# Gates of z by tanh per block on ScalarE and two GpSimd operations, in place of SiLU per tile

## What was changed

ScalarE evicts each Z block with a factor of 0.5 and then computes the tanh of the block into one of two buffers. GpSimd multiplies the tanh by the halved block and adds the halved block to it: with h = z/2, h tanh(h) + h is SiLU(z). The samples' 16 columns get an add of their own. The SiLU calls at a chunk's end are gone; VectorE's multiplication by the gate waits for GpSimd. GpSimd also issues the weight loads of the later Z jobs, now one after the last block of each tile, in place of two after each chunk's scaling; the loads of the jobs S stand behind its last gate in its program.

```diff
--- before.py
+++ after.py
@@ -151,7 +151,7 @@
         pe_smp, act_smp, dve_smp = sig("pe_smp"), sig("act_smp"), sig("dve_smp")
         pe_sum, act_sq = sig("pe_sum"), sig("act_sq")
         act_gate, dve_gate = sig("act_gate"), sig("dve_gate")
-        act_z, dve_z = sig("act_z"), sig("dve_z")
+        act_z, dve_z, pool_z = sig("act_z"), sig("dve_z"), sig("pool_z")
         act_zn, dve_zn, pe_zn = sig("act_zn"), sig("dve_zn"), sig("pe_zn")
         act_norm, dve_norm, pe_norm = sig("act_norm"), sig("dve_norm"), sig("pe_norm")
         pe_out, act_out, dve_out = sig("pe_out"), sig("act_out"), sig("dve_out")
@@ -236,6 +236,7 @@
         sxp = smp_f[:, 0:384].rearrange("p (a b) -> p a b", a=24)
         decx, dtx, xdts, ysT = [smp_f[:, 384 + 256 * i:640 + 256 * i].rearrange("p (a b) -> p a b", a=16) for i in range(4)]
         yg_s = smp_f[:, 1408:1920].rearrange("p (q a b) -> p q a b", q=2, a=16)
+        ztanh = [gi[:, 1024:1728].bitcast(F32), smp_f[:, 1408:1760]]
         sacc = smp_f[:, 1920:2048].rearrange("p (a b) -> p a b", a=2)
         ps = E(nc.psum_tensor("ps", [128, 4096], F32))
 
@@ -992,24 +993,37 @@
 
 
         def z_copy_act(e, n):
             j, kind, c0, c1, bk = BLOCKS[n]
             i = JOBS[j][1]
+            zr = zraw[i % 2][:, c0:c1]
             e.wait_ge(*pe_mm.at(n))
             if i >= 2 and c0 == 0:
-                e.wait_ge(*act_z.at("sample", i - 2))
-            e.copy(out=zraw[i % 2][:, c0:c1], in_=bank(bk)[:, 0:c1 - c0]).then_inc(*act_ev(n))
-
-        def z_silu_act(e, i):
-            e.wait_ge(*act_ev.at(OF_JOB[JZ + i][2]))
-            if i == 14:
+                e.wait_ge(*pool_z.at(OF_JOB[j - 2][2]))
+            e.activation(out=zr, in_=bank(bk)[:, 0:c1 - c0], func=AF.Copy, scale=0.5).then_inc(*act_ev(n))
+            e.wait_ge(*act_ev.at(n))
+            if n - OF_JOB[JZ][0] >= 2:
+                e.wait_ge(*pool_z.at(n - 2))
+            e.activation(out=ztanh[n % 2][:, 0:c1 - c0], in_=zr, func=AF.Tanh).then_inc(*act_z("tanh", n))
+        def z_gate_pool(e, n):
+            j, kind, c0, c1, bk = BLOCKS[n]
+            i = JOBS[j][1]
+            lo = max(c0, OWN0)
+            e.wait_ge(*act_z.at("tanh", n))
+            if n == OF_JOB[JZ][0]:
+                e.wait_ge(*dve_conv.at("tap", JZ - 1, 2))
+            elif i == 14 and c0 == 0:
                 e.wait_ge(*d_scr.at())
-            if i < 2:
-                e.wait_ge(*dve_conv.at("tap", JZ - 1, 2))
-            e.activation(out=zt[i], in_=zraw[i % 2][:, OWN0:NE], func=AF.Silu).then_inc(*act_z("silu", i))
-            e.activation(out=szs[:, i, :], in_=zraw[i % 2][:, 0:16], func=AF.Silu).then_inc(*act_z("sample", i))
+            th, zr = ztanh[n % 2][:, 0:c1 - c0], zraw[i % 2][:, c0:c1]
+            e.tensor_tensor(out=th, in0=th, in1=zr, op=ALU.mult).then_inc(*pool_z("product", n))
+            e.wait_ge(*pool_z.at("product", n))
+            if c0 == 0:
+                e.tensor_tensor(out=szs[:, i, :], in0=th[:, 0:16], in1=zr[:, 0:16], op=ALU.add).then_inc(*pool_z("sample", i))
+            e.tensor_tensor(out=zt[i][:, lo - OWN0:c1 - OWN0], in0=th[:, lo - c0:], in1=zr[:, lo - c0:], op=ALU.add).then_inc(*pool_z(n))
 
         def z_gate_dve(e, i):
-            e.wait_ge(*act_z.at("silu", i))
+            e.wait_ge(*pool_z.at(OF_JOB[JZ + i][2]))
             e.tensor_tensor(out=post[i][:, OWN0:NE], in0=post[i][:, OWN0:NE], in1=zt[i], op=ALU.mult).then_inc(*dve_z(i))
 
 
@@ -1469,28 +1483,17 @@
                     e.wait_ge(*dve_dt.at("dta", "O", 1))
                     e.activation(out=dtS[:, 1, :], in_=dtS[:, 1, :], func=AF.Exp).then_inc(*act_smp("da"))
             gate = iter(range(OF_JOB[JZ][0], OF_JOB[JS][0]))
-            copied, gated = 0, 0
             for _ in range(Z_FIRST - 2):
                 z_copy_act(e, next(gate))
-                copied += 1
             conv_silu_act(e, JZ - 1)
             bc_act(e)
             for _ in range(2):
                 z_copy_act(e, next(gate))
-                copied += 1
             sconv_act(e, 1)
             for i in range(-1, 8):
                 for part, _ in enumerate(ssd_act(e, i)):
                     for _ in range(Z_PARTS.get((i, part), 0)):
                         z_copy_act(e, next(gate))
-                        copied += 1
-                    if i < 0 and part == 0:
-                        z_silu_act(e, 0)
-                        z_silu_act(e, 1)
-                        gated = 2
-                while gated < copied // 3:
-                    z_silu_act(e, gated)
-                    gated += 1
             fin_act(e)
             steps = smp_steps_act(e)
             for j in range(JS, JS + 64):
@@ -1603,11 +1606,15 @@
                 if j == 2:
                     e.wait_ge(*act_hn.at("square", 5))
                 w_pool(e, j)
+            gate = iter(range(OF_JOB[JZ][0], OF_JOB[JS][0]))
             for i in range(-1, 8):
                 ssd_pool(e, i)
-                if 0 <= i < 6:
-                    w_pool(e, JZ + 4 + 2 * i)
-                    w_pool(e, JZ + 5 + 2 * i)
+                for _ in range((Z_FIRST if i < 0 else 0) + sum(Z_PARTS.get((i, part), 0) for part in range(6))):
+                    n = next(gate)
+                    j = BLOCKS[n][0]
+                    z_gate_pool(e, n)
+                    if n == OF_JOB[j][2] and j + 4 < JS:
+                        w_pool(e, j + 4)
             for j in range(JS, JS + 64):
                 w_pool(e, j)
                 if JS + 40 <= j < JS + 56 and j % 2 == 0:
```

## The computation

```python
z_ssd, xbc, dt_raw, z_sc, b_sc, c_sc, h_sc = jnp.split(hn @ w_in, SPLITS, axis=-1)
...
y, new_state = ssd_chunked(xs, dt, a, bm, cm)          # prompt
y, new_state = ssd_recurrent(xs, dt, a, bm, cm, state) # samples
...
y = y.reshape(b, t, D_SSD) * jax.nn.silu(z_ssd.astype(jnp.float32))
y_ssd = rmsnorm(y, ssd_norm_w)
...
out = jnp.concatenate([y_ssd, y_sc], axis=-1) @ w_out
```

## The kernel as it stood

| what | value |
| --- | --- |
| time, median of 3 runs | 1449.51 us (1447.92 to 1450.92) |
| time of the profiled execution, span of its slowest core | 1447.04 us, 1445.5 us |
| busy in the span: PE, DVE, ACT, POOL | 1337.2, 825.2, 625.6, 107.0 us |
| chain that ended last: PE, DVE, DMA, ACT | 73%, 8%, 7%, 5% |
| busy from 520 to 550 us (30 us): PE, DVE, ACT, POOL | 26.80, 19.68, 19.33, 4.69 us |
| eviction of a Z block (L1000), 48 times | 459 ns mean |
| SiLU of a tile's own columns (L1008), 16 times | 1050 ns mean |
| GpSimd's scaling of the state, 128x2048 f32 (L872) | 3615 ns mean |
| landing of a weight tile, issue to end (median) | 7.3 us |
| TensorE begins the jobs S | 671.86 us |

### Profiler output for the unedited kernel

One profiled execution on the slowest core, in us unless ns is written; L12 is line 12 of the kernel. 1 busy time (PEld: TensorE's weight loads), 2 busy tenths in 40 slices (PEclk: granted clock), 3 DMA queues, 4 the chain that ended last, 5 costly groups with the idle time before them and its releaser, 6 DMA issues.

```text
span 1445.5 us, 25256 instructions; the slowest of 8 cores (1431.6 to 1445.5 us)
## 1 busy us (share of the span) xinstructions
PE 1337.2 (93%) x8918; PEld 795.4 (55%) x8918; DVE 825.2 (57%) x1782; ACT 625.6 (43%) x1269; POOL 107.0 (7%) x153
## 2 busy tenths in 40 slices
PE   1799999999998888888999899999999998999996
PEld 1465555666665555544656566665666643444442
DVE  4457785555556665665367986655756265211217
ACT  4468774475545577573455334433443110000004
POOL 0100000000011121120000000000110000000000
PEclk9889999999999999999999999999999999999999
DMA  9846543434122113106558789989997558222225
GB/s 260 172 106 139 119 89 64 74 59 79 43 45 46 30 31 59 30 10 130 113 113 163 146 182 173 199 167 176 201 186 159 117 117 237 59 58 58 59 58 237
DMA packets 72303, 164.98 MB, mean 114 GB/s; under 512 B 4042, under 2 KB 39242, under 8 KB 66804
## 3 DMA queue, kind: packets, MB, share of 16 engines
q0 software_dynamic: 20160, 81.93, 34.8%
q1 hardware_dynamic: 51648, 81.05, 19.2%
q10 hardware_dynamic: 372, 0.38, 0.1%
HBM read 218.48 MB, written 27.32 MB: 170 GB/s over the span
## 4 chain that ended last, share of the span: by engine, by line
PE 73%; DVE 8%; DMA 7%; ACT 5%; issue 4%; SPq 0%; DVEq 0%; ACTq 0%
PE ps L464 51%; PE ps L1295 14%; DMA s_Sf<-scr 2%; DMA s_big<-xs 2%; DMA s_Sf<-xs 2%; ACT s_gi L782 1%; DMA s_post<-sssm 1%; DVE s_post L829 1%; DVE s_gi L844 1%; DMA ssm_smp<-s_post 1%; PE ps L338 1%; PE ps L679 1%; DVE s_post L986 1%; ACT s_Sb L1364 1%; DVE s_Sf L864 1%
## 5 line engine op out<-in xcount | busy, mean ns | idle before, releaser
L464 PE MATMUL ps<-s_big,s_Wp 128*128 128x352 bf16 x4992 | 777.5, 316 | 8.4 <-DVE s_tsb L1150 5.0
L464 PEld LDWEIGHTS ps<-s_big,s_Wp 128*128 128x128 bf16 x4992 | 490.6, 99 | 275.2 <-issue 10.3
L531 DVE SCALAR_TENSOR_TENSOR s_big<-s_big,s_cvec 128x1040 f32<-128x1040 f32 (+1 forms) x132 | 173.2, 1312 | 50.7 <-ACT s_big L505 40.9
L464 PE MATMUL ps<-s_post,s_Wp 128*128 128x512 bf16 x640 | 146.6, 389 | 2.6 <-DVE s_ss L312 2.6
L986 DVE SCALAR_TENSOR_TENSOR s_post<-s_Sf,s_smp_f,s_post 128x128 f32<-128x128 f32 x256 | 88.9, 347 | 79.2 <-DMA s_Sf<-scr 39.6
L443 POOL DMA_DIRECT2D s_Wp<-w_cols x124 | 66.0, 534 | 862.2 <-PE ps L464 825.1
L1295 PE MATMUL ps<-s_Wp,s_gi 128*128 128x512 bf16 x512 | 112.9, 383 | 5.4 <-DVE s_gi L1083 5.4
L1295 PE MATMUL ps<-s_Wp,s_post 128*128 128x512 bf16 x512 | 111.5, 379 | 0.0
L464 PEld LDWEIGHTS ps<-s_post,s_Wp 128*128 128x128 bf16 x640 | 62.9, 100 | 77.6 <-issue 9.8
L1364 ACT ACTIVATE s_Sb<-s_big 128x2048 bf16<-128x2048 f32 x6 | 11.5, 1911 | 205.6 <-DVE s_big L1330 205.6
L975 ACT ACTIVATE s_post<-s_post,s_smp_f 128x128 f32<-128x128 f32 x256 | 86.5, 391 | 25.9 <-DMA s_post<-sssm 18.7
(11 more groups left out here) (231 smaller groups left out, 1281.9 us busy)
## 6 DMA issues: line engine op xcount, KB each, us to landing
s_Wp<-w_cols POOLq DMA_DIRECT2D x124, 512.0 KB, 7.3
ssm_smp<-s_post SPq DMA_DIRECT2D x16, 1024.0 KB, 11.2
s_Wp<-w_out POOLq DMA_DIRECT2D x7, 2048.0 KB, 13.5
s_gi<-xs SPq DMA_DIRECT2D x12, 1024.0 KB, 8.7
s_Sf<-scr SPq DMA_DIRECT2D x16, 512.0 KB, 13.8
s_big<-xs SPq DMA_DIRECT2D x6, 1024.0 KB, 23.9
y_own<-s_big SPq DMA_DIRECT2D x6, 1024.0 KB, 3.9
s_Sf<-xs SPq DMA_DIRECT2D x2, 1024.0 KB, 15.1
```

What stands on the lines that cost most here:

```text
L464: ins = e.matmul(bank(bk)[:, 0:c1 - c0], lhsT=Wslot[s][:, kt, :], rhs=src[:, kt, c0:c1], start=(kt == 0), stop=(kt == 15))
L531: e.scalar_tensor_tensor(out=acc[rb][:, lo:hi], in0=raw[rb][:, i + lo:i + hi], scalar=cw(i, ct), in1=acc[rb][:, lo:hi], op0=ALU.mult, op1= ...
```

## Forecast, written ahead of the run

TensorE was taken as the bound between 430 and 672 us, though not without gaps. A gain of 11 us less 3 and 5 us given back made 3 us faster: 1446.5 us, range 1438 to 1457 us.

## Measured

The edit hardly moved the run time (+0.49%).

| what | value |
| --- | --- |
| time after, median | 1456.77 us |
| time before, median of the executions beside it | 1449.41 us |
| ratio after to before | 1.0049, 95% interval 1.0034 to 1.0063 |
| time of the profiled execution after, span of its slowest core | 1457.91 us, 1456.4 us |
| busy in that span: PE, DVE, ACT, POOL | 1332.9, 850.7, 613.7, 210.1 us |

The forecast was 1446.5 us and faster; the kernel became about 7 us slower.

The account below looks back on a forecast made before the run.

Parts of the forecast that it names:

- The middle: Heads of the SSD chunks: exponentials start about 3.5 us earlier, TensorE's wait for them vanishes; gain 11 us.
- The start: Ahead of the first chunk: third tanh waits for GpSimd's first gate, SiLU and tanh alternate with table loads; loss about 3 us.
- The end: Next stage's first weights, issued after GpSimd's last gate, land some 7.3 us later and state loads compete; loss about 5 us.
- The forecast's way to a slower time: Next stage's weights fall behind state loads, 12 us stall, half the middle gain lost: 1459 us; slower overall had 0.32.

## Review

### Why the prediction was wrong

The main cause of the loss: GpSimd issued the first weight loads of the next stage (the jobs S) only behind its last gate, and on three of the eight cores VectorE held that gate up, so that TensorE stood still for 18.9 to 19.5 us where it had not waited for a weight before. The time is that of the slowest core. With VectorE held back and nothing else changed, the kernel went from 1.0049 to 0.9983 of the time before.

- **The middle.** The gain was forecast from TensorE's wait for ScalarE's exponentials (11.2 us), which should vanish once table loads and SiLUs left the head of each chunk. The mechanism was right: the wait fell to 2.0 us, 16 table loads of 1283 ns became one, and the stretch of the chunks went from 206.4 to 197.6 us on the median core (204.8 to 208.6 before, 195.5 to 198.6 after). Forecast 11 us, measured about 9.
- **The start.** A loss of 3 us was forecast, from SiLU and tanh each loading a table and from the third tanh waiting for GpSimd's first gate. Measured: 2 us more to the first exponential (23.05 against 21.1). The tables had no part in it: no load stood between SiLU and tanh. The wait for GpSimd was there, 2.63 us.
- **The end: the step that failed.** The forecast put it at 5 us, with GpSimd's last gate taken to run unhindered and the first tile landing 7.3 us after its issue. It gave no time to VectorE's multiplications by the gates, which run just then. From the last state sum of the chunks to the first matmul of the next stage the kernel before took 8.1 us. After the change five cores took 10.1 to 12.6 us, 2 to 4.5 us more: for them the forecast is about right, and they reached the next stage 1 to 5 us earlier than the median core before, counted from the first Z eviction. Three cores took 24.8 to 25.7 us, 17 us more. For core 1, one of these, the sum against the median core before is 2.0 - 8.4 + 17.6 = 11 us slower.
- **What made 17 out of 5.** On those three cores GpSimd's last product took 5.55 to 5.90 us in place of 0.93, while VectorE ran its multiplications of two bf16 tiles, some 0.68 us each, without a gap. The loads left 10.8 us after the last state sum, not 4.5 as on the other five, and behind the first loads of the samples' states; the first tile then took 13.8 to 14.7 us to land, not 5.5 to 8.0. With VectorE's multiplications held until the last gate, the product took 0.93 us on every core and TensorE waited at most 7.8 us. That the state loads ahead are what slows the tile is read from the order on the cores; it was not tried by itself.
- **The place of the loads, and not the gates on GpSimd.** The old kernel with nothing but the late loads was slower too, 1.0041 (1.0015 to 1.0066). With the new gates and the first three loads put back early, TensorE's wait was gone on every core, although the long product still came on several, and the next stage began at 655.8 to 661.7 us against 665.7 to 671.7. Cores at the usual clock then had a median span of 1426.6 us against 1438.5 before. The whole kernel did not get faster by it, 1.0120 of the time before (1.0079 to 1.0162): in each of its executions some cores had a lower granted clock in the next stage, 0.81 for some 160 us where the trace has it. Why is open.
- **The forecast's way to a slower time.** It named the weights falling behind the state loads, with 1459 us, and was right in that. That 1459 is close to the measured 1456.77 us is in part luck: the stall cost 17 us and not 12, and the other half of the reason, half the middle gain lost to GpSimd and VectorE meeting on operands, did not come. They did meet in the chunks (VectorE's products of decay and mask went from a mean of 691 ns to 1290 ns), and it cost next to nothing there: TensorE's wait for what uses them was 0.3 to 0.4 us in the whole stretch. It cost where GpSimd was ahead of a load that TensorE needed.
- **The slowest core.** The forecast added up one core's terms, and the time is that of the slowest of eight: what three cores of eight lose is a loss, whatever the other five gain. In the profiled execution the slowest one, 1456.4 us, owes part of it to the later wait of 13.0 us behind a load of the samples' states; the next one took 1448.4 us. Whether the late start brought that wait on is open; the kernel with the early loads had one of 9.7 us of the same kind on one core, so it can come without it.

### What to carry to other kernels

An engine that issues DMAs is a queue: work put on it delays every load that stands behind that work in its program. Here the later issue alone cost TensorE a wait of 3.6 to 5.8 us; where the issue slipped so far that another queue's loads got ahead, the wait was 19 us. When work moves to GpSimd, look first at which DMA issues come behind it and whether they can stand ahead of it. When GpSimd holds something that the next stage needs, a VectorE that has nothing urgent may be better held back: here that took the kernel from 1.0049 to 0.9983 of the time before.

### What the runs showed of the hardware that was not expected

In these traces GpSimd's and VectorE's operations on two SBUF tiles hold each other up for whole instructions, in either direction. VectorE behind GpSimd, in a chunk of the kernel after (core 2; VectorE, then GpSimd):

```profile
539.47 4.12 DVE L823 TENSOR_TENSOR s_gi<-s_gi 128x1024 bf16<-128x1024 bf16 x1 [0.21 <-ACT s_gi L783]
```

```profile
538.52 3.63 POOL L873 TENSOR_TENSOR s_Sf<-s_Sf,s_tsb 128x2048 f32<-128x2048 f32 x1
542.10 0.93 POOL L1019 TENSOR_TENSOR s_gi<-s_gi 128x352 f32<-128x352 f32 x1
```

An operation that took 0.69 us in the kernel before took 4.12 us and ended 0.6 us after GpSimd's two, whose times (3.63 and 0.93 us) are those they have elsewhere (3.62 and 0.93). The Trainium skill, "SBUF — State Buffer", section "Who interferes with whom", says that a VectorE instruction with two SBUF inputs contends with a GpSimd instruction that reads SBUF, and calls the shared port pair "an exclusive lock"; these rows agree. What was not expected is that a run of back-to-back VectorE instructions need not let a waiting GpSimd instruction in between two of them: 0.93 us became 5.55 to 5.90 us on three cores. On the other five the product, started 2.2 to 2.3 us into the run, took 0.96 to 1.02 us. On the three TensorE had run the last Z block at a granted clock of 0.59 to 0.60, so for the most part at the lower level (1.2 GHz), in 4.1 to 4.3 us in place of 2.55 at 1.00; the product came later for it, 4.0 to 4.4 us into the run. What decides who gets in was not tried.
